# Routing each half of the tokens on its own, and two engines on one modulation

## The chip, the cores and the metric

The kernel runs on one core of a Trainium2 chip. The metric is device time in microseconds (us); the time before is the median of three runs. The core's engines each work through a queue of their own in order and meet at semaphores: TensorE (PE) multiplies matrices, VectorE (DVE) and ScalarE (ACT) work elementwise, GpSimd (POOL) and SyncE (SP) start transfers here.

## What is computed

Two decoder layers over 256 tokens of 1024 features, each a token mixer and a channel mixer, between RMS norms modulated by a condition vector. The change lies in the channel mixer of the second layer, a mixture of eight experts of which each token takes two:

```python
def _moe(h, w_router, b_router, w_gu, w_down):
    logits = (h @ w_router).astype(jnp.float32) + b_router.astype(jnp.float32)
    top_vals, top_idx = lax.top_k(logits, TOP_K)
    top_w = jax.nn.softmax(top_vals, axis=-1)
    ...
    for e in range(N_EXPERTS):
        out = out + gates[..., e:e + 1].astype(h.dtype) * _swiglu(h, w_gu[e], w_down[e])
```

Here h = RMSNorm(x) * (1 + scale) + shift, with scale and shift of the layer's modulation.

## The kernel before

The 256 tokens lie as two halves of 128 rows (`TC` = 2, index c). All weights pass through a ring of six 1 MB buffers: SP starts a load as soon as the buffer's last reader has increased `freed`. Each piece is split into an upper part in a rounded format (ACT, `ehi`, signal `hi_done`) and a lower rest (DVE, `elo`, L1626, signal `freed`), and PE multiplies upper by upper, upper by lower and lower by upper.

Ahead of the experts lies the router. PE turns x (`turn_rows`, L2290) and multiplies it by the modulated router weights (`route`, L2295), both halves into bank 0 of PSUM; one signal, `lg_mm`, says that both are there. DVE scales the logits (L1634, after a reciprocal at L1185 for each half), compares each expert with each other (`level` L1640, `above` L1642, L1644, L1646), sums to a rank (L1647) and marks the members (L1648, signal `member_ok`) and the first and second choice (`one`, L1650). PE counts the members ahead of each token (L2318, L2319, signal `pos_mm`); from that DVE works out the row in the expert's list (`over` L1654, `place` L1655 and L1656, `chosen` L1657, `row_f` L1659), and a 0/1 matrix `sel0` for each half that picks the tokens of expert 0 (L1662, L1665, signal `sel0_ok`). Up to `sel0` each DVE instruction works on both halves at once, or the two halves stand directly behind each other, and a helper `link` lets the next one wait for the one before.

PE then multiplies the normalised rows by `sel0` (`picked`, L2329): eight groups of 128 feature columns, two to a PSUM bank (banks 1, 2, 3, 7), each the sum over both halves. `e_x01` tells that the first two groups of four are there, `e_xT` that all four are. ACT modulates the eight groups (`x_first`, L1006: times scale plus shift) into `xe32` and rounds four at a time into `xe_hi` (L1010); DVE takes the rest (`x_lo`, L1701).

DVE's queue behind `sel0` is, in this order: three instructions to `diff` (L1667 to L1669, signal `wt_a`), the lists for POOL (`row_in`, `row_out`), the number of visits (`n_last`, signal `visit_ok`), then `elo(0, 0)`, `x_lo(0, 0)`, `gate_rows` (L1258), `x_lo(0, 1)`, `elo(0, 1)`, `elo(0, 2)`. ACT waits for `wt_a` and takes an exponential (L997) before the first `x_first`. PE's first visit takes `xe_hi` of piece 0 (L2372), then `xe_lo` (L2380), then the lower part of the weights (L2384), and so on piece by piece (L2379, L2380, L2384). Then come seven more visits of the same kind, each over 18 pieces. `keep_clock` (L1923) is a number of matmuls without use for the result, and `gate_spread` (L1962) four large ones that spread a gate over the rows.

Of the kernel before, what the change touches and what calls it, by code (L numbers as in the profile page):

```python
# [83 lines left out]
def trunk(nc, x_d, c_d, pos_d, ada_w, ada_b, norm_g, sb_w_in, sb_w_out, mla_w_in, mla_g_q, mla_w_q_up,  # L84
# [83 lines left out]
    with ctx:  # L168
# [231 lines left out]
        sel0_ok = sem("sel0_ok")  # L400
# [201 lines left out]
        def _(act):  # L602
# [396 lines left out]
            def x_first(b):  # L999
                for a in range(4):  # L1000
# [8 lines left out]
                act.wait_ge(e_t, b + 1)  # L1009
                act.activation(xe_hi[:, 4 * b:4 * b + 4, :], xe32[:, 4 * b:4 * b + 4, :], ACT.Copy).then_inc(e_xhi, 1)  # L1010
# [112 lines left out]
        def _(dve):  # L1123
# [505 lines left out]
            for c in range(TC):  # L1629
                rms(6, c)  # L1630
            dve.wait_ge(lg_mm, 1)
            dve.wait_ge(bias_ok, 1)
            for c in range(TC):
                ins = dve.scalar_tensor_tensor(lg[:, c, :], ps[:, 0, c * LW:c * LW + E], rstd[:, 6, c:c + 1], lg_add[:, :],  # L1634
                                               ALU.mult, ALU.add)
            link(ins)
            other = lg[:, :, :].unsqueeze(2).broadcast_to([P, TC, E, E])
            own = lg[:, :, :].unsqueeze(3).broadcast_to([P, TC, E, E])
            for c in range(TC):
                dve.tensor_tensor(level[:, c, :, :], other[:, c, :, :], own[:, c, :, :], ALU.is_ge)  # L1640
            for c in range(TC):
                ins = dve.tensor_tensor(above[:, c, :, :], other[:, c, :, :], own[:, c, :, :], ALU.is_gt)  # L1642
            link(ins)
            link(dve.tensor_tensor(level[:, :, :, :], level[:, :, :, :],  # L1644
                                   earlier[:, :, :].unsqueeze(1).broadcast_to([P, TC, E, E]), ALU.mult))
            link(dve.tensor_tensor(above[:, :, :, :], above[:, :, :, :], level[:, :, :, :], ALU.max))  # L1646
            link(dve.tensor_reduce(rank[:, :, :], above[:, :, :, :], AX.X, ALU.add))  # L1647
            dve.tensor_scalar(member[:, :, :], rank[:, :, :], 2.0, None, ALU.is_lt).then_inc(member_ok, 1)  # L1648
            for r in range(2):
                ins = dve.tensor_scalar(one[:, r, :, :], rank[:, :, :], float(r), None, ALU.is_equal)  # L1650
            link(ins)
            dve.wait_ge(pos_mm, 1)
            where = ps[:, 0, 256:256 + TC * E].rearrange("p (c e) -> p c e", c=TC)
            dve.tensor_scalar(over[:, :, :], where, float(CAP), float((E - 1) * CAP), ALU.is_ge, ALU.mult)  # L1654
            link(dve.tensor_tensor(place[:, :, :], where, row_of[:, :].unsqueeze(1).broadcast_to([P, TC, E]), ALU.add))  # L1655
            link(dve.tensor_tensor(place[:, :, :], place[:, :, :], over[:, :, :], ALU.add))  # L1656
            link(dve.tensor_tensor(chosen[:, :, :, :], one[:, :, :, :],  # L1657
                                   place[:, :, :].unsqueeze(1).broadcast_to([P, 2, TC, E]), ALU.mult))
            link(dve.tensor_reduce(row_f[:, :, :], chosen[:, :, :, :], AX.X, ALU.add))  # L1659
            dve.wait_ge(consts, 11)  # L1660
            for c in range(TC):
                ins = dve.tensor_scalar(sel0[:, c, :], slot_no[:, :], row_f[:, 0, c:c + 1], None, ALU.is_equal)  # L1662
            link(ins)
            for c in range(TC):
                ins = dve.scalar_tensor_tensor(sel0[:, c, :], slot_no[:, :], row_f[:, 1, c:c + 1], sel0[:, c, :],  # L1665
                                               ALU.is_equal, ALU.add).then_inc(sel0_ok, 1)
# [850 lines left out]
```

## Time and profile before

| what | us |
| --- | --- |
| median of the runs (818.07 to 818.16) | 818.12 |
| the profiled execution's own time | 818.32 |
| its span, first to last instruction | 816.8 |
| route's last matmul to the first picked one, about | 418.0 to 422.95 |
| the first matmul of the first visit | 426.62 |

The span is cut into stretches by the times of the instructions; the profile gives for each the busy time of the engines, and for each instruction start, duration and what it waited for. PE's busy time counts pipelined matmuls whole, so the starts tell more than the busy share.

### The profile page before, as it was taken

The page shows a single profiled execution, that of the slowest core. Times are in us where ns is not written, and L with a number is a line of the kernel's source. Part 1 is how long each engine was busy: PE and PEld are TensorE (multiplying, and loading weights), DVE is VectorE, ACT ScalarE, POOL GpSimd, SP SyncE. Part 2 cuts the span into 40 slices and gives each one's busy share as a digit, 9 for nine tenths or more (in the row PEclk, how much of TensorE's full clock was granted, in tenths as well). Part 3 has the DMA queues.
Part 4 walks back from the last instruction along what each step waited for, and adds up shares of the span by engine and source line. Part 5 has one row for each costly group of instructions (what it writes and reads, how often), then busy time and mean ns, then how long its engine had stood idle before and what let it go on. Part 6 is the DMA issues. An engine that isn't in the chain of part 4 may idle for free.

```text
span 816.8 us, 12490 instructions
## 1 busy us (share of the span) xinstructions
PE 793.8 (97%) x4680; PEld 707.5 (87%) x4680; DVE 692.5 (85%) x586; ACT 542.4 (66%) x575; POOL 47.2 (6%) x54
## 2 busy tenths in 40 slices
PE   4999999999999999999999999999999999999995
PEld 4999788999999888999888888888888888888884
DVE  4898798789989986878479898988989898898998
ACT  5447846534344334667388897978788797878875
POOL 1000020020000300000011000000000000000120
PEclk9999999999999999999999999999999999999998
DMA  8999676599999996499929999999999999999992
GB/s 335 422 424 380 247 285 231 197 363 350 360 374 402 349 381 263 136 383 420 420 68 400 426 393 415 351 424 359 404 400 359 412 353 426 353 411 392 367 408 79
DMA packets 46793, 284.31 MB, mean 348 GB/s; under 512 B 6028, under 2 KB 6031, under 8 KB 21156
## 3 DMA queue, kind: packets, MB, share of 16 engines
q1 hardware_dynamic: 41002, 269.06, 84.1%
q0 software_dynamic: 3584, 12.60, 4.0%
q10 hardware_dynamic: 2170, 2.13, 0.8%
q8 instruction: 26, 0.43, 0.2%
q14 instruction: 11, 0.09, 0.0%
HBM read 258.09 MB, written 25.17 MB: 347 GB/s over the span
## 4 chain that ended last, share of the span: by engine, by line
PE 82%; DVE 6%; issue 4%; ACT 4%; DMA 2%; POOL 1%; SPq 0%; DVEq 0%; ACTq 0%; POOLq 0%
PE ps L2384 9%; PE ps L2380 8%; PE ps L2379 8%; PE ps L1870 7%; PE ps L1874 7%; PE ps L1878 7%; PE ps L2396 4%; PE ps L2395 4%; PE ps L2400 4%; PE ps L1808 3%; PE ps L1806 3%; PE ps L1807 3%; DVE w_lo L1134 2%; DVE acc L1174 2%; PE ps L1825 1%
## 5 line engine op out<-in xcount | busy, mean ns | idle before, releaser
L1626 DVE TENSOR_TENSOR w_lo<-ring,w_hi 128x2048 fp32r<-128x2048 f32 (+1 forms) x96 | 209.9, 2200 | 29.7 <-ACT w_hi L969 29.4
L623 ACT ACTIVATE w_hi<-ring 128x2048 fp32r<-128x2048 f32 (+1 forms) x56 | 106.4, 1900 | 135.3 <-PE ps L1878 80.0
L969 ACT ACTIVATE w_hi<-ring 128x2048 fp32r<-128x2048 f32 (+1 forms) x96 | 174.9, 1839 | 8.8 <-PE ps L2384 8.8
L1134 DVE TENSOR_TENSOR w_lo<-ring,w_hi 128x2048 fp32r<-128x2048 f32 (+1 forms) x56 | 129.8, 2320 | 34.4 <-ACT w_hi L623 34.2
L1870 PE MATMUL ps<-hT,w_hi 128*128 128x256 f32 x480 | 116.9, 280 | 0.2 <-ACT hT L725 0.2
L1874 PE MATMUL ps<-hT,w_hi 128*128 128x256 f32 x480 | 116.5, 279 | 0.0
L1878 PE MATMUL ps<-hT,w_lo 128*128 128x256 f32 x480 | 116.4, 279 | 0.0
L1626 DVE TENSOR_TENSOR m_lo<-ring,m_hi 128x1536 fp32r<-128x1536 f32 (+1 forms) x48 | 92.7, 1930 | 2.3 <-ACT m_hi L969 1.9
L2380 PE MATMUL ps<-w_hi,xe_lo 128*128 128x512 f32 (+1 forms) x256 | 92.3, 376 | 0.0
L2379 PE MATMUL ps<-w_hi,xe_hi 128*128 128x512 f32 (+1 forms) x224 | 85.1, 380 | 0.0
L1870 PEld LDWEIGHTS ps<-hT,w_hi 128*128 128x128 f32 x480 | 82.6, 188 | 0.5 <-issue 0.4
L1878 PEld LDWEIGHTS ps<-hT,w_lo 128*128 128x128 f32 x480 | 82.4, 188 | 0.0
L969 ACT ACTIVATE m_hi<-ring 128x1536 fp32r<-128x1536 f32 (+1 forms) x48 | 78.0, 1624 | 6.6 <-PE ps L2384 5.6
L1874 PEld LDWEIGHTS ps<-hT,w_hi 128*128 128x128 f32 x480 | 82.3, 187 | 0.0
L1153 DVE SCALAR_TENSOR_TENSOR acc<-ring,cond,acc 128x2048 f32<-128x2048 f32 x28 | 68.8, 2458 | 0.9
L2384 PE MATMUL ps<-w_lo,xe_hi 128*128 128x512 f32 (+1 forms) x256 | 65.2, 376 | 0.1
L2380 PEld LDWEIGHTS ps<-w_hi,xe_lo 128*128 128x128 f32 x256 | 48.1, 188 | 7.3
L2384 PEld LDWEIGHTS ps<-w_lo,xe_hi 128*128 128x128 f32 x256 | 47.3, 188 | 8.1 <-DVE w_lo L1626 0.5
L2395 PE MATMUL ps<-w_hi,eT_hi 128*128 128x512 f32 x128 | 51.4, 402 | 0.0
L2396 PE MATMUL ps<-w_hi,eT_lo 128*128 128x512 f32 x128 | 50.1, 392 | 0.0
L2379 PEld LDWEIGHTS ps<-w_hi,xe_hi 128*128 128x128 f32 x224 | 42.1, 188 | 6.0
L2380 PE MATMUL ps<-m_hi,xe_lo 128*128 128x384 f32 (+1 forms) x128 | 46.5, 363 | 0.0
(418 smaller groups left out, 1462.9 us busy)
## 6 DMA issues: line engine op xcount, KB each, us to landing
ring<-in_moe_w_gu SPq DMA_DIRECT2D x64, 1024.0 KB, 6.7
ring<-in_ada_w SPq DMA_DIRECT2D x48, 1024.0 KB, 7.4
ring<-in_moe_w_down SPq DMA_DIRECT2D x32, 1024.0 KB, 7.3
ring<-in_moe_w_gu SPq DMA_DIRECT2D x32, 768.0 KB, 7.6
ring<-in_ffn_w_gu SPq DMA_DIRECT2D x22, 1024.0 KB, 6.3
ring<-in_sb_w_in SPq DMA_DIRECT2D x12, 1024.0 KB, 9.2
ring<-in_moe_w_down SPq DMA_DIRECT2D x16, 768.0 KB, 6.6
ring<-in_ffn_w_down SPq DMA_DIRECT2D x11, 1024.0 KB, 6.9
```

The lines of the kernel that those rows point to most:

```text
L623: act.activation(split_of(m)[0][:, 0:cols_n], ring[n % R][:, 0:cols_n], ACT.Copy).then_inc(hi_done, 1)
L969: act.activation(m_hi[k % NB][:, 0:n_c], ring[(N0 + k) % R][:, 0:n_c], ACT.Copy).then_inc(hi_done, 1)
L1134: dve.tensor_tensor(split_of(m)[1][:, 0:cols_n], ring[n % R][:, 0:cols_n], split_of(m)[0][:, 0:cols_n].bitcast(F32), ALU.subtract).then_in ...
L1626: dve.tensor_tensor(m_lo[k % NB][:, 0:n_c], ring[(N0 + k) % R][:, 0:n_c], m_hi[k % NB][:, 0:n_c].bitcast(F32), ALU.subtract).then_inc(free ...
L1870: return pe.matmul(at(f), bh[:, k, f * P:(f + 1) * P], hT_hi[:, k0 + k, :], start=(begin and k == 0 and f % 2 == 0), stop=False, skip_grou ...
L1874: return pe.matmul(at(f), bh[:, k, f * P:(f + 1) * P], hT_lo[:, k0 + k, :], start=False, stop=stop, skip_group_check=True)
L1878: return pe.matmul(at(f), bl[:, k, f * P:(f + 1) * P], hT_hi[:, k0 + k, :], start=False, stop=stop, skip_group_check=True)
L2379: pe.matmul(o, xe_hi[:, 2 * q + h, :], bh[:, h, s, :], start=q + h == 0, stop=False)
L2380: pe.matmul(o, xe_lo[:, 2 * q + h, :], bh[:, h, s, :], start=False, stop=False)
L2384: ins = pe.matmul(ps[:, 2 * j + s, 0:gw[j]], xe_hi[:, 2 * q + h, :], bl[:, h, s, :], start=False, stop=q == 3 and h == 1)
L2395: pe.matmul(o, eT_hi[:, f, :], bh[:, h, :], start=f == 0, stop=False)
L2396: pe.matmul(o, eT_lo[:, f, :], bh[:, h, :], start=False, stop=False)
```

## The change

The logits of half 1 get a bank of their own (bank 6), and `lg_mm`, `member_ok` and `pos_mm` count once for each half. DVE's single chain becomes two chains of half the width (`compared`, `ranked`, `placed_at`, `selected`), interleaved by hand in the order shown. PE works out the positions of half 0 ahead of `gate_spread` and those of half 1 behind it; its filling matmuls go from 3 and 5 to 2 and 3. PE picks all eight groups from half 0 first, then adds half 1. Behind its last `sel0` DVE waits for `e_xT` 1 and modulates groups 2 and 3 of the eight; ACT does the other six, and waits for DVE's two (`x23_ok`) ahead of the first `xe_hi`.

```diff
@@ -997,7 +997,7 @@
             act.activation(wt[:, 1, :], diff[:, :], ACT.Exp).then_inc(wt_ok, 1)
             def x_first(b):
-                for a in range(4):
+                for a in range(4 if b else 2):
                     if a == 0:
                         act.wait_ge(e_x01, b + 1)
                     if a == 2:
@@ -1007,6 +1007,8 @@
                                          ACT.Identity, scale=scale[:, 3, k:k + 1], bias=shift[:, 3, k:k + 1])
                 ins.then_inc(e_t, 1)
                 act.wait_ge(e_t, b + 1)
+                if b == 0:
+                    act.wait_ge(x23_ok, 1)
                 act.activation(xe_hi[:, 4 * b:4 * b + 4, :], xe32[:, 4 * b:4 * b + 4, :], ACT.Copy).then_inc(e_xhi, 1)
             def x_half(n, b):
@@ -1626,44 +1628,57 @@
                 dve.tensor_tensor(m_lo[k % NB][:, 0:n_c], ring[(N0 + k) % R][:, 0:n_c],
                                   m_hi[k % NB][:, 0:n_c].bitcast(F32), ALU.subtract).then_inc(freed, 1)
-            for c in range(TC):
+            def compared(c):
+                own_lg = lg[:, c, :].unsqueeze(2).broadcast_to([P, E, E])
+                other_lg = lg[:, c, :].unsqueeze(1).broadcast_to([P, E, E])
                 rms(6, c)
-            dve.wait_ge(lg_mm, 1)
-            dve.wait_ge(bias_ok, 1)
-            for c in range(TC):
-                ins = dve.scalar_tensor_tensor(lg[:, c, :], ps[:, 0, c * LW:c * LW + E], rstd[:, 6, c:c + 1], lg_add[:, :],
-                                               ALU.mult, ALU.add)
-            link(ins)
-            other = lg[:, :, :].unsqueeze(2).broadcast_to([P, TC, E, E])
-            own = lg[:, :, :].unsqueeze(3).broadcast_to([P, TC, E, E])
-            for c in range(TC):
-                dve.tensor_tensor(level[:, c, :, :], other[:, c, :, :], own[:, c, :, :], ALU.is_ge)
-            for c in range(TC):
-                ins = dve.tensor_tensor(above[:, c, :, :], other[:, c, :, :], own[:, c, :, :], ALU.is_gt)
-            link(ins)
-            link(dve.tensor_tensor(level[:, :, :, :], level[:, :, :, :],
-                                   earlier[:, :, :].unsqueeze(1).broadcast_to([P, TC, E, E]), ALU.mult))
-            link(dve.tensor_tensor(above[:, :, :, :], above[:, :, :, :], level[:, :, :, :], ALU.max))
-            link(dve.tensor_reduce(rank[:, :, :], above[:, :, :, :], AX.X, ALU.add))
-            dve.tensor_scalar(member[:, :, :], rank[:, :, :], 2.0, None, ALU.is_lt).then_inc(member_ok, 1)
-            for r in range(2):
-                ins = dve.tensor_scalar(one[:, r, :, :], rank[:, :, :], float(r), None, ALU.is_equal)
-            link(ins)
-            dve.wait_ge(pos_mm, 1)
-            where = ps[:, 0, 256:256 + TC * E].rearrange("p (c e) -> p c e", c=TC)
-            dve.tensor_scalar(over[:, :, :], where, float(CAP), float((E - 1) * CAP), ALU.is_ge, ALU.mult)
-            link(dve.tensor_tensor(place[:, :, :], where, row_of[:, :].unsqueeze(1).broadcast_to([P, TC, E]), ALU.add))
-            link(dve.tensor_tensor(place[:, :, :], place[:, :, :], over[:, :, :], ALU.add))
-            link(dve.tensor_tensor(chosen[:, :, :, :], one[:, :, :, :],
-                                   place[:, :, :].unsqueeze(1).broadcast_to([P, 2, TC, E]), ALU.mult))
-            link(dve.tensor_reduce(row_f[:, :, :], chosen[:, :, :, :], AX.X, ALU.add))
-            dve.wait_ge(consts, 11)
-            for c in range(TC):
-                ins = dve.tensor_scalar(sel0[:, c, :], slot_no[:, :], row_f[:, 0, c:c + 1], None, ALU.is_equal)
-            link(ins)
-            for c in range(TC):
-                ins = dve.scalar_tensor_tensor(sel0[:, c, :], slot_no[:, :], row_f[:, 1, c:c + 1], sel0[:, c, :],
-                                               ALU.is_equal, ALU.add).then_inc(sel0_ok, 1)
+                dve.wait_ge(lg_mm, c + 1)
+                dve.wait_ge(bias_ok, 1)
+                link(dve.scalar_tensor_tensor(lg[:, c, :], ps[:, (0, 6)[c], 0:E], rstd[:, 6, c:c + 1], lg_add[:, :],
+                                              ALU.mult, ALU.add))
+                dve.tensor_tensor(level[:, c, :, :], other_lg, own_lg, ALU.is_ge)
+                link(dve.tensor_tensor(above[:, c, :, :], other_lg, own_lg, ALU.is_gt))
+                link(dve.tensor_tensor(level[:, c, :, :], level[:, c, :, :], earlier[:, :, :], ALU.mult))
+            def ranked(c):
+                link(dve.tensor_tensor(above[:, c, :, :], above[:, c, :, :], level[:, c, :, :], ALU.max))
+                link(dve.tensor_reduce(rank[:, c, :], above[:, c, :, :], AX.X, ALU.add))
+                dve.tensor_scalar(member[:, c, :], rank[:, c, :], 2.0, None, ALU.is_lt).then_inc(member_ok, 1)
+                for r in range(2):
+                    ins = dve.tensor_scalar(one[:, r, c, :], rank[:, c, :], float(r), None, ALU.is_equal)
+                link(ins)
+            def placed_at(c):
+                dve.wait_ge(pos_mm, c + 1)
+                where = ps[:, 0, 256 + c * E:256 + (c + 1) * E]
+                dve.tensor_scalar(over[:, c, :], where, float(CAP), float((E - 1) * CAP), ALU.is_ge, ALU.mult)
+                link(dve.tensor_tensor(place[:, c, :], where, row_of[:, :], ALU.add))
+            def selected(c):
+                link(dve.tensor_tensor(place[:, c, :], place[:, c, :], over[:, c, :], ALU.add))
+                link(dve.tensor_tensor(chosen[:, :, c, :], one[:, :, c, :],
+                                       place[:, c, :].unsqueeze(1).broadcast_to([P, 2, E]), ALU.mult))
+                link(dve.tensor_reduce(row_f[:, :, c], chosen[:, :, c, :], AX.X, ALU.add))
+                dve.wait_ge(consts, 11)
+                link(dve.tensor_scalar(sel0[:, c, :], slot_no[:, :], row_f[:, 0, c:c + 1], None, ALU.is_equal))
+                dve.scalar_tensor_tensor(sel0[:, c, :], slot_no[:, :], row_f[:, 1, c:c + 1], sel0[:, c, :],
+                                         ALU.is_equal, ALU.add).then_inc(sel0_ok, 1)
+            compared(0)
+            ranked(0)
+            compared(1)
+            placed_at(0)
+            ranked(1)
+            selected(0)
+            placed_at(1)
+            selected(1)
+            dve.wait_ge(e_xT, 1)
+            for k in (2, 3):
+                ins = dve.tensor_scalar(xe32[:, k, :], ps[:, 2, (k % 2) * P:(k % 2 + 1) * P], scale[:, 3, k:k + 1],
+                                        shift[:, 3, k:k + 1], ALU.mult, ALU.add)
+            ins.then_inc(x23_ok, 1)
             link(dve.tensor_tensor(gap[:, :, :], one[:, 1, :, :], one[:, 0, :, :], ALU.subtract))
             link(dve.tensor_tensor(gap[:, :, :], gap[:, :, :], lg[:, :, :], ALU.mult))
             dve.tensor_reduce(diff[:, :], gap[:, :, :], AX.X, ALU.add).then_inc(wt_a, 1)
@@ -2292,7 +2307,7 @@
             def route(c, ks):
                 for k in ks:
-                    ins = pe.matmul(ps[:, 0, c * LW:(c + 1) * LW].rearrange("p (r e) -> p r e", e=E), xT32[:, c, k, :],
+                    ins = pe.matmul(ps[:, (0, 6)[c], 0:LW].rearrange("p (r e) -> p r e", e=E), xT32[:, c, k, :],
                                     wr_mod[:, k, :].unsqueeze(1).broadcast_to([P, LW // E, E]),
                                     start=(k == 0), stop=(k == DC - 1))
                 return ins
@@ -2304,24 +2319,26 @@
             route(0, range(4))
             turn_rows(1)
             pe.wait_ge(xr_d, 1)
-            route(0, range(4, DC))
+            route(0, range(4, DC)).then_inc(lg_mm, 1)
             pe.wait_ge(xr_a, 2)
             route(1, range(4))
             pe.wait_ge(xr_d, 2)
             route(1, range(4, DC)).then_inc(lg_mm, 1)
-            keep_clock(3, 5)
-            gate_spread(3, 4)
-            pe.wait_ge(member_ok, 1)
-            for c in range(TC):
+            def positions(c):
+                pe.wait_ge(member_ok, c + 1)
                 o = ps[:, 0, 256 + c * E:256 + (c + 1) * E]
                 if c:
                     pe.matmul(o, ones_r[:, :], member[:, 0, :], start=True, stop=False)
-                ins = pe.matmul(o, before_r[:, :], member[:, c, :], start=(c == 0), stop=True)
-            ins.then_inc(pos_mm, 1)
+                pe.matmul(o, before_r[:, :], member[:, c, :], start=(c == 0), stop=True).then_inc(pos_mm, 1)
+            keep_clock(2, 5)
+            positions(0)
+            gate_spread(3, 4)
+            positions(1)
             for c in range(TC):
                 ins = pe.matmul(ps[:, 6, 0:E], ones_r[:, :], member[:, c, :], start=(c == 0), stop=(c == TC - 1))
             ins.then_inc(count_mm, 1)
-            keep_clock(5, 7)
+            keep_clock(3, 7)
             pe.wait_ge(xhat_done, TC * 4)
@@ -2331,14 +2348,12 @@
                                  skip_group_check=True)
             pe.wait_ge(sel0_ok, 1)
-            for k in range(2):
+            for k in range(DC):
                 picked(0, k)
             pe.wait_ge(sel0_ok, 2)
             for b in range(2):
                 for a in range(4):
                     k = 4 * b + a
-                    if k >= 2:
-                        picked(0, k)
                     ins = picked(1, k)
                     if a == 1:
                         ins.then_inc(e_x01, 1)
```

## Rows read from the trace of the kernel before

**Rows 1.** Windows: busy time (instructions) of each engine, granted TensorE clock, DMA share, GB/s.
```profile
426.80:431.40 4.60, 4.60 (x20) 3.48 (x19) 4.37 (x5) 4.55 (x7) 3.69 (x4) 1.00 0.85 203
431.50:800.00 368.50, 368.48 (x1783) 316.40 (x1784) 329.90 (x215) 302.81 (x273) 17.58 (x20) 1.00 0.98 389
```

**Rows 2.** Chain that ended last, into the first visit: start, us, what.
```profile
429.27 2.21 DVE w_lo L1626
...
431.52 1.20 PE ps L2384 x4
```

**Rows 3.** Timeline of PE, router: start, us, line, tiles, count, idle before.
```profile
415.21 2.82 PE L2295 MATMUL ps<-wr_mod,xT 128*128 128x96 f32 x24
417.86 0.86 PE L1923 MATMUL ps<-ones 128*128 128x128 f32 x6
418.56 1.88 PE L1962 MATMUL ps<-acc,ones 128*128 128x512 f32 x4
...
422.95 3.81 PE L2329 MATMUL ps<-sel,xhat 128*128 128x128 f32 x32 [0.63 <-DVE sel L1665]
```

**Rows 4.** Timeline of DVE, from the reciprocal of half 1 to the picks' matrices.
```profile
417.03 0.16 DVE L1185 RECIPROCAL rstd<-rstd 128x1 f32<-128x1 f32 x1 [0.79 <-ACT rstd L636]
418.12 0.36 DVE L1634 SCALAR_TENSOR_TENSOR lg<-ps,rstd,lg_add 128x8 f32<-128x8 f32 x2 [0.92 <-PE ps L2295]
418.51 0.36 DVE L1640 TENSOR_TENSOR level<-lg 128x64 f32<-128x64 f32 x2
...
419.18 0.29 DVE L1644 TENSOR_TENSOR level<-level,earlier 128x128 f32<-128x128 f32 x1
...
420.23 0.25 DVE L1650 TENSOR_SCALAR one<-rank 128x16 f32<-128x16 f32 x2
420.99 0.17 DVE L1654 TENSOR_SCALAR over<-ps 128x16 f32<-128x16 f32 x1 [0.51 <-PE ps L2319]
...
421.27 0.18 DVE L1656 TENSOR_TENSOR place<-place,over 128x16 f32<-128x16 f32 x1
...
421.94 0.48 DVE L1662 TENSOR_SCALAR sel<-slot_no,row_f 128x128 f32<-128x128 f32 x2
422.45 0.61 DVE L1665 SCALAR_TENSOR_TENSOR sel<-slot_no,row_f,sel 128x128 f32<-128x128 f32 x2
```

**Rows 5.** Timeline of VectorE behind the picks' matrices.
```profile
422.99 0.17 DVE L1667 TENSOR_TENSOR gap<-one 128x16 f32<-128x16 f32 x1
...
424.07 2.28 DVE L1626 TENSOR_TENSOR w_lo<-ring,w_hi 128x2048 fp32r<-128x2048 f32 x1
426.51 0.69 DVE L1701 TENSOR_TENSOR xe_lo<-xe,xe_hi 128x512 fp32r<-128x512 f32 x1 [0.16 <-ACT xe_hi L1010]
427.12 1.22 DVE L1258 TENSOR_TENSOR gate<-ps,gate 128x1024 f32<-128x1024 f32 x1
```

**Rows 6.** Timeline of ACT at the modulation.
```profile
423.66 0.20 ACT L997 ACTIVATE wt<-diff 128x2 f32<-128x2 f32 x1 [1.33 <-DVE diff L1669]
424.12 1.70 ACT L1006 ACTIVATE xe<-ps,shift,scale 128x128 f32<-128x128 f32 x4 [0.26 <-PE ps L2329]
425.85 0.63 ACT L1010 ACTIVATE xe_hi<-xe 128x512 fp32r<-128x512 f32 x1
426.39 1.49 ACT L1006 ACTIVATE xe<-ps,shift,scale 128x128 f32<-128x128 f32 x4
```

**Rows 7.** Groups by line of DVE, other tensor-scalar instructions that read PSUM: busy us, mean ns.
```profile
L1206 DVE TENSOR_SCALAR t<-ps,scale,shift 128x256 f32<-128x256 f32 x10 | 5.0, 537 | 0.5 <-PE ps L1933 0.5
...
L1371 DVE TENSOR_SCALAR ang<-ps,pos_f 128x32 f32<-128x32 f32 x4 | 0.7, 244 | 0.0
```

**Rows 8.** Windows of the end of the span, columns as in the first group.
```profile
809.00:811.00 2.00, 0.00 (x0) 0.00 (x0) 2.00 (x4) 1.48 (x5) 0.00 (x0) 1.00 0.00 0
811.00:812.00 1.00, 0.00 (x0) 0.00 (x0) 0.96 (x3) 0.45 (x3) 0.00 (x0) 0.52 0.00 0
```

More of the change, by code:

```diff
@@ L399, in trunk @@
         s_blank, blank_ok = sem("s_blank"), sem("blank_ok")
-        sel0_ok = sem("sel0_ok")
+        sel0_ok, x23_ok = sem("sel0_ok"), sem("x23_ok")
         sel_ok, sel_mm, selT_ok = sem("sel_ok"), sem("sel_mm"), sem("selT_ok")
```

## The prediction

> **What bounds the kernel now.** I read the windows first. From 431.5 to 800 us PE is busy for the whole stretch at the full granted clock (1.00, the 2.4 GHz level), and the list of PE's waits has none in it [rows 1]. So the visits that follow the router have no slack: what reaches PE later at 431.5 ends later at the end of the span, and what reaches it earlier is kept. The load ring is not the bound, though its engines are 0.98 busy, since PE never waits for it.
>
> The chain of waits, read backwards from 431.5, shows who sets that moment: PE's lower product of the second weight piece starts at 431.52, right behind DVE's `elo(0, 1)`, which ended at 431.48 [rows 2]. The start of the first visit at 426.62 decides less than it seems: PE works through 20 instructions there in 4.60 us [rows 1] and then stands for DVE. The question for the change is when DVE finishes `elo(0, 1)`, not when the picks are ready.
>
> The timelines give the order. Route's 24 instructions run from 415.21 to 418.03, the picks from 422.95 to 426.76 [rows 3]. DVE works from 418.12 to 423.06 on the router [rows 4], then with hardly a gap: `diff` and the lists from 422.99, `elo(0, 0)` from 424.07, `x_lo(0, 0)` at 426.51, `gate_rows` at 427.12 [rows 5]. It stood for ACT only 0.16 us there, and 0.24 us ahead of `x_lo(0, 1)` (428.34, where `gate_rows` ends, to 0.69 ahead of the 429.27 of [rows 2]). ACT starts modulating at 424.12, 0.46 behind the exponential [rows 6].
>
> **The change, part by part.** Prices of DVE: two linked `lg` take 0.39, so one 0.25; four 64-wide compares take 0.67, which is three of 0.14 and a linked one of 0.25 (the whole chain on half the width: 0.25 a step, where 128 wide takes 0.32); two narrow `one` take 0.25, so 0.08 and 0.17; `over` and `place` 0.28; the three steps to `row_f` 0.67; the two halves of `sel0` 0.28 and 0.35 each [rows 4]. A linked step adds 0.03.
>
> *Half 0.* The eighth of route's 24 instructions completes half 0: 415.21 + 7 x 0.11 + 0.28 = 416.26 [rows 3]; with 0.10 to DVE, `compared(0)` starts at 416.36. It costs 0.25 + 0.14 + 0.25 + 0.25 = 0.89, `ranked(0)` 0.25 + 0.25 + 0.08 + 0.08 + 0.20 = 0.86: 418.11. All of it lies in time in which DVE waited for route's end (0.92 us ahead of `lg`) and for the reciprocal (0.79) [rows 4].
>
> *Half 1, interleaved.* The reciprocal of half 1 is now queued behind `ranked(0)`: 418.11 + 0.20 = 418.31 instead of 417.03. It holds up ACT's second normalised half by some 0.4 us, which only the picks need, three us later: no cost. Then `compared(1)` 0.89, `placed_at(0)` 0.28, `ranked(1)` 0.86: 420.34. `selected(0)` is 0.67 + 0.31 + 0.35, so `sel0` of half 0 is complete at 421.67, against 422.80 before. `placed_at(1)` and `selected(1)` follow, and half 1 is complete at 423.20, against 423.06. More instructions on half the width give back nothing in sum; only half 0 is early.
>
> *PE.* Fillers of 0.117 each [rows 3]: two (four instructions) end at 418.33, positions of half 0 take 0.12, `gate_spread` 1.72 to 420.17; the members of half 1 are there at 420.15; positions and counts 0.47, three fillers 0.70: 421.38. PE is ready, and picks at 421.67 + 0.15 = 421.82. The picks are 0.114 apart ((3.81 - 0.28) / 31) [rows 3]. Half 0 takes 16, so half 1 is wanted at 423.64 and is there at 423.20: hidden. `e_x01` comes at 424.2, `e_xT` 1 after 24 instructions at 421.82 + 23 x 0.114 + 0.28 = 424.72, `e_xT` 2 at 425.63, 1.1 us earlier than before. That is the gain on PE.
>
> *The added wait.* DVE is done with `sel0` at 423.20 and now stands for `e_xT` 1 until 424.82: 1.62 us of nothing. Queued behind it are the two new instructions, `diff`, for which ACT waits ahead of all its modulation, and the whole run up to `elo(0, 1)`, for which PE waits. That is the weak place of the change.
>
> *The two new instructions* are tensor-scalar reads of 128 columns of PSUM. None stands in the trace. The same operation takes 0.537 on 256 columns and 0.244 on 32 [rows 7]; on a line between them 0.37, and with a start 0.08 ahead of the end of the one before, 0.287 from start to start: 0.57 for two. From below 0.20 from start to start (128 columns out of SBUF, `sel0`'s pair of 0.48 less 0.28 [rows 4]), from above 0.45 (256 columns): 0.40 to 0.90. I take 0.57, since 128 lies between measured widths of the same operation.
>
> *Sum on DVE.* 424.82 + 0.57 = 425.39 for the first `gap`, 422.99 before: 2.40 late. From there to `elo(0, 0)` 1.08 as before (424.07 - 422.99 [rows 5]): 426.47. The run from there has no gap left: `elo` 2.20, `x_lo` 0.61, `gate_rows` 1.14, `x_lo` 0.61 (each its duration less 0.08 [rows 5]): `elo(0, 1)` starts at 431.03 and ends at 433.31. Before it ended at 431.48. The two waits for ACT that it swallows (0.40) and the overlaps of 0.08 are why 2.40 shrinks to **1.83 us late**.
>
> *Is ACT later still?* `diff` reaches it 0.67 after the first `gap` (423.66 - 422.99): 426.06. Modulation starts at some 426.2, two instructions 0.86 [rows 6], `xe_hi` at 427.05 to 427.7 (426.48 before), the other four 1.52 behind it, second `xe_hi` done at 429.75. DVE wants them at 428.67 and 430.42. So the saving of 0.84 us on ACT and its later start are both covered by DVE; with DVE's run on time they would decide.
>
> *PE's own path.* `xe_hi` at 427.7, first products 0.92, then a stand until `x_lo(0, 0)` at 429.4, 16 instructions of 0.23 to 433.1, and 0.2 of waiting for `elo(0, 1)`. The late point is DVE's. POOL's lists, the loads that `elo(0, 0)` releases and the number of visits also move by 2.4; they have other work behind and ahead of them until the second visit.
>
> Against the profiled execution: span 816.8 + 1.8 = 818.6; with the 1.5 around the span 820.1. The median of the runs is 0.2 below that execution, so **820.0 us**.
>
> Of the new reads, the Trainium skill's VectorE: DVE Perf Modes (the errata section on SBUF-source operations) has 120 cycles plus the columns out of PSUM, by which 128 columns would be 0.26 us (an estimate from its table) and the sum 1.6 late. It would give 0.39 for 256 columns where the row has 0.537 [rows 7], so the row decides.
>
> **Rivals.** (a) *Not slower: DVE's order isn't binding.* What is left then is ACT's path: `e_x01` at 424.2, two modulations, `x23_ok` at 425.5, `xe_hi` from 425.6 instead of 425.85: 0.25 faster, 817.9. It decides where `elo(0, 1)` can start by 429.2, which needs the first `gap` by 423.56 (5.64 us of work lie between), so `e_xT` 1 some 1.8 us before my 424.72, at 422.9. For it: PE could pick from 421.38, but that is only 0.44 of the 1.8. Against it: DVE's half steps would have to cost a third less.
>
> (b) *PE's clock falls.* PE now stands from 425.6 to 427.8 and again from 428.7 to 429.4. At the end of the span PE has no matmul from 809 on; the clock reads 1.00 up to 811 and 0.52 in the next us, half clock, the 1.2 GHz level [rows 8]. So a stand of little more than 2 us was followed by the fall there; mine is 2.1 and then work. At half clock the 16 instructions behind 429.4 take 7.3 us instead of 3.7: 3.4 more past DVE's point, some 823.4, more if it lasts. Against it: two stretches of work break the idle. The Trainium skill's TensorE: Matmul & The Clock Gate (Why this matters for your kernels) warns of idle gaps between bursts of matmuls; the row at the end agrees that idleness costs the clock.
>
> (c) *Later slack gives it back.* 1.8 late at 431.5, but 818.1 in the end. Rows 1 speak against it: no wait of PE up to 800.
>
> **How the numbers follow.** Two per mille, 1.64 us, is about what a measurement here can tell from no change. The forecast, late by DVE's queue: 0.80. Its bounds: 0.17 less or 0.33 more for the new reads, 0.44 less if the picks start with PE's floor at 421.38, 0.3 more if the half steps cost a tenth more: 1.2 to 2.5, 819.3 to 820.6. Its sum is near the limit of 1.64, so of the 0.80 I put 0.62 above it and 0.18 within. (b) 0.08, slower; (a) 0.06 and (c) 0.04, both within; faster by some way not seen 0.02. Slower 0.70, same 0.28, faster 0.02. The range leaves out (a), (c) and most of (b): 818.9 to 821.0, a little wider than the bounds.
>
> **What would show it.** A timeline with `sel0` of half 0 near 421.7 and picks near 421.8 shows the halves right; DVE idle for about 1.6 us ahead of two tensor-scalars of 0.37 released by the picks, the added wait; `elo(0, 1)` ending near 433.3 with PE's lower product at its heels, the sum. Wrong it is if PE's lower product starts by 432, if the windows near 428 show a granted clock below 1.00, or if PE's start moves and the span does not.

## The result, and the profile after

The kernel after takes 820.55 us (median of 7 runs, 819.00 to 821.36) against 818.07 for the kernel before (7 runs, 817.78 to 818.18): a ratio of 1.0029, 95% interval 1.0020 to 1.0038. It is slower by 2.48 us, where the forecast (820.0 against 818.12) has 1.88. The profiled execution took 820.55, with a span of 819.0.

This execution comes to the router 0.87 us earlier than that of before: the fillers behind `route` start at 416.99, in [rows 3] at 417.86. The same kernel once more (below) has them at 417.94, so this shift belongs to the execution and not to the change. Absolute times of two traces are therefore not compared; all that follows is measured from the start of these fillers. From there PE's lower product of the second piece started 431.52 - 417.86 = 13.66 us later in the kernel before [rows 2, 3]. This distance is called D below.

Timeline of DVE in the kernel after (start, us, line, tiles, count, idle before):

```profile
420.43 0.35 DVE L1666 SCALAR_TENSOR_TENSOR sel<-slot_no,row_f,sel 128x128 f32<-128x128 f32 x1
...
421.90 0.35 DVE L1666 SCALAR_TENSOR_TENSOR sel<-slot_no,row_f,sel 128x128 f32<-128x128 f32 x1
423.88 0.73 DVE L1679 TENSOR_SCALAR xe<-ps,scale,shift 128x128 f32<-128x128 f32 x2 [1.63 <-PE ps L2346]
424.53 0.17 DVE L1682 TENSOR_TENSOR gap<-one 128x16 f32<-128x16 f32 x1
...
425.62 2.28 DVE L1628 TENSOR_TENSOR w_lo<-ring,w_hi 128x2048 fp32r<-128x2048 f32 x1
...
430.15 2.28 DVE L1628 TENSOR_TENSOR w_lo<-ring,w_hi 128x2048 fp32r<-128x2048 f32 x1
```

DVE has the first picking matrix at 420.78 and the second at 422.25, and then does nothing for 1.63 us, released by PE's picks. Only behind the two new reads come `gap`, the lists and the first `elo` (425.62), which in [rows 5] followed the matrices at once. The second `elo` ends at 432.43.

Timeline of ACT in the kernel after:

```profile
425.20 0.20 ACT L997 ACTIVATE wt<-diff 128x2 f32<-128x2 f32 x1 [3.30 <-DVE diff L1684]
425.31 0.79 ACT L1006 ACTIVATE xe<-ps,shift,scale 128x128 f32<-128x128 f32 x2
426.13 0.63 ACT L1012 ACTIVATE xe_hi<-xe 128x512 fp32r<-128x512 f32 x1
```

ACT modulates two groups instead of four, but stands 3.30 us for `diff`, 1.33 in [rows 6]. It is relieved of work and held up by the same DVE.

Timeline of PE in the kernel after:

```profile
416.99 0.64 PE L1938 MATMUL ps<-ones 128*128 128x128 f32 x4
...
420.93 3.81 PE L2346 MATMUL ps<-sel,xhat 128*128 128x128 f32 x32 [0.18 <-DVE sel L1666]
426.94 1.19 PE L2387 MATMUL ps<-w_hi,xe_hi 128*128 128x512 f32 x4 [2.20 <-ACT xe_hi L1012]
428.55 1.59 PE L2395 MATMUL ps<-w_hi,xe_lo 128*128 128x512 f32 x4 [0.43 <-DVE xe_lo L1716]
429.95 1.91 PE L2399 MATMUL ps<-w_lo,xe_hi 128*128 128x512 f32 x4
...
433.92 1.07 PE L2399 MATMUL ps<-w_lo,xe_hi 128*128 128x512 f32 x4
```

D is 433.92 - 416.99 = 16.93, that is 3.27 more than before, where the forecast has 1.83. DVE was done with `elo(0, 1)` at 432.43; PE came 1.49 later. The four products at 429.95 take 1.91, a row further down 1.07. Windows of the kernel after (columns as in [rows 1]; the granted clock is the third number from the right):

```profile
428.00:429.00 1.00, 0.57 (x3) 0.41 (x3) 1.00 (x2) 0.97 (x3) 0.86 (x1) 1.00 0.00 0
429.00:430.00 1.00, 1.00 (x5) 0.77 (x4) 1.00 (x2) 1.00 (x1) 0.83 (x1) 0.56 1.17 147
430.00:431.00 1.00, 1.00 (x4) 0.81 (x3) 1.00 (x2) 0.98 (x2) 0.70 (x2) 0.50 0.71 238
431.00:432.00 1.00, 1.00 (x4) 0.80 (x3) 1.00 (x1) 0.99 (x2) 1.00 (x1) 0.50 1.10 344
432.00:433.00 1.00, 1.00 (x5) 0.74 (x4) 1.00 (x2) 1.00 (x3) 1.00 (x1) 0.73 0.95 205
433.00:434.00 1.00, 1.00 (x6) 0.82 (x5) 1.00 (x1) 1.00 (x2) 0.69 (x2) 1.00 0.83 315
434.50:800.00 365.50, 365.50 (x1772) 313.96 (x1771) 326.03 (x214) 298.07 (x267) 16.17 (x20) 1.00 0.98 391
```

PE stood for 2.20 and for 0.43 us, and its clock then fell to 0.50, the 1.2 GHz level, for some 3.4 us. From 434.5 to 800 PE is busy throughout, as in [rows 1]: nothing later gives the loss back. From the fillers to the end of the span this execution takes 819.0 - 416.99 = 402.0 us, that of before 816.8 - 417.86 = 398.9, so 3.1 of the 3.27 are still there at the end. Its time is only 2.2 longer because it came to the router 0.87 earlier.

So two causes are to be told apart: DVE's queue, with the wait ahead of everything the first visit needs, and the clock behind PE's stand.

### The profile page after: what moved, and what is told of

Read it like the earlier page. It is cut to its first block, busy times and chain, and to the rows that moved or that the text cites. A ratio compares the mean times of both kernels' runs of the same rounds, so it can differ in the third digit from the quotient of the medians.

```text
span 819.0 us, 12492 instructions
## 1 busy us (share of the span) xinstructions
PE 793.9 (97%) x4674; PEld 707.3 (86%) x4674; DVE 695.3 (85%) x599; ACT 541.8 (66%) x573; POOL 47.1 (6%) x54
## 4 chain that ended last, share of the span: by engine, by line
PE 81%; DVE 7%; issue 5%; ACT 3%; DMA 2%; POOL 1%; SPq 0%; DVEq 0%; ACTq 0%; POOLq 0%
PE ps L2395 9%; PE ps L2399 9%; PE ps L2394 8%; PE ps L1885 7%; PE ps L1889 7%; PE ps L1893 7%; PE ps L2411 4%; PE ps L2410 4%; PE ps L2415 4%; PE ps L1823 3%; PE ps L1822 3%; PE ps L1821 3%; DVE w_lo L1136 2%; DVE acc L1176 2%; PE ps L1840 1%
```

## The experiments

Each median stands beside that of the kernel before on the same chip. D is from the profiled execution.

| kernel | median, before (us) | ratio, 95% interval | D, more than 13.66 |
| --- | --- | --- | --- |
| after, first time | 820.55, 818.07 | 1.0029, 1.0020 to 1.0038 | 16.93, +3.27 |
| after once more | 820.27, 818.29 | 1.0024, 1.0015 to 1.0033 | 15.51, +1.85 |
| fillers in the stand | 820.00, 818.14 | 1.0024, 1.0014 to 1.0034 | 15.50, +1.84 |
| halves alone | 818.22, 818.14 | 1.0005, 0.9996 to 1.0014 | 13.66, 0.00 |
| two engines alone | 820.49, 818.14 | 1.0026, 1.0016 to 1.0037 | 17.16, +3.50 |
| reads behind the lists | 819.10, 818.14 | 1.0012, 1.0003 to 1.0021 | 14.41, +0.75 |
| wait alone | 820.22, 818.29 | 1.0023, 1.0012 to 1.0033 | 14.88, +1.22 |
| longer wait | 821.78, 818.29 | 1.0041, 1.0027 to 1.0055 | 16.39, +2.73 |
| another order | 818.55, 818.29 | 1.0001, 0.9992 to 1.0010 | 13.04, -0.62 |
| rows first | 817.71, 817.99 | 0.9997, 0.9988 to 1.0006 | 13.03, -0.63 |
| before, rows first | 818.05, 817.99 | 1.0000, 0.9991 to 1.0009 | 13.66, 0.00 |
| parts | 817.89, 817.99 | 1.0000, 0.9991 to 1.0009 | 12.22, -1.44 |

**Fillers in the stand.** Nine of the filling matmuls stand between the picks and the first visit of the kernel after.

```diff
+            keep_clock(9, 0)
             pe.wait_ge(visit_ok, 1)
```

> The changed kernel with nine fillers on TensorE (bank 0, free by then) between the picks and the first visit, some 2.1 us, so that TensorE has work while it would stand for xe_hi. Nothing else moves. Theory A (two causes: VectorE's queue makes its lower part of piece 1 late by 1.8 us, and the stand lets TensorE's clock fall, which adds 1.6 more at the same place): the granted clock stays 1.00 from 429 to 433, TensorE's lower product of piece 1 follows VectorE's elo(0, 1) within 0.1 us instead of 1.65 us behind it, and the time is 1.0 to 1.8 us above the kernel before, with a spread of its runs like that of the kernel before (some 0.4 us). Rival B (the half clock only fills time in which TensorE would wait for VectorE anyway): as the changed kernel, 2.5 us above the kernel before. Rival C (the fall has another cause than the stand): the clock falls here too.

Timeline of PE with the fillers:

```profile
418.01 0.64 PE L1938 MATMUL ps<-ones 128*128 128x128 f32 x4
...
427.95 1.19 PE L2388 MATMUL ps<-w_hi,xe_hi 128*128 128x512 f32 x4 [0.18 <-ACT xe_hi L1012]
429.57 1.20 PE L2396 MATMUL ps<-w_hi,xe_lo 128*128 128x512 f32 x4 [0.43 <-DVE xe_lo L1716]
...
433.51 1.20 PE L2400 MATMUL ps<-w_lo,xe_hi 128*128 128x512 f32 x4
```

The stand of 2.20 shrinks to 0.18 (the second, 0.43, stays), the clock reads 1.00 from the fillers behind `route` to 811, and D is 1.84 more than before. DVE's queue alone makes the forecast's 1.83. The median stays 1.86 above before, a little over the expected 1.0 to 1.8, and the runs spread from 819.35 to 820.96, not over some 0.4. The fillers bring no gain that shows beside the kernel after (1.86 above before here, 1.98 for the kernel after in its second set of runs).

**The kernel after once more**, unchanged.

> The changed kernel itself once more, beside the others on one chip, to have its time and the spread of its runs next to those of the kernel with fillers (1.9 us above the kernel before, clock held). Theory A, two causes: 2.0 to 2.6 us above the kernel before, with a wider spread than the kernel before; the part above 1.9 is the clock's share on the average, since the fall need not cost the same in each execution. Rival B: the same 1.9 us, and the fall in the first profile was chance.

Timeline of PE in this execution:

```profile
417.94 0.64 PE L1938 MATMUL ps<-ones 128*128 128x128 f32 x4
...
427.87 1.18 PE L2387 MATMUL ps<-w_hi,xe_hi 128*128 128x512 f32 x4 [2.17 <-ACT xe_hi L1012]
429.51 1.19 PE L2395 MATMUL ps<-w_hi,xe_lo 128*128 128x512 f32 x4 [0.46 <-DVE xe_lo L1716]
430.54 1.09 PE L2399 MATMUL ps<-w_lo,xe_hi 128*128 128x512 f32 x4
...
433.45 1.19 PE L2399 MATMUL ps<-w_lo,xe_hi 128*128 128x512 f32 x4
```

The same kernel with the same stand (2.17 and 0.46) keeps its clock: the four products take 1.09, not 1.91, and D is 15.51. The fall belongs to the execution, not to the kernel, and where it comes it costs 16.93 - 15.51 = 1.42. So the clock held with the fillers doesn't show that the fillers held it. The median, 1.98 above before, lies between what theory A (2.0 to 2.6) and rival B (1.9) expected.

**Halves alone.** The two new reads and the wait go, ACT modulates all eight groups again.

```diff
-            dve.wait_ge(e_xT, 1)
-            for k in (2, 3):
...
-            ins.then_inc(x23_ok, 1)
...
-                for a in range(4 if b else 2):
+                for a in range(4):
...
-                if b == 0:
-                    act.wait_ge(x23_ok, 1)
```

> The change without its second part: the router by halves stays, ScalarE modulates all eight groups, VectorE has no wait for the picks. Theory A: VectorE is done with sel0 0.14 us later than before and goes straight on; ScalarE's first modulation waits for e_x01 some 0.2 us later than before; so elo(0, 1) ends 0.1 to 0.3 us later than in the kernel before, counted from route, no stand of TensorE, no fall of the clock: 0.1 to 0.3 us slower than the kernel before if both reach the router at the same time, and up to 0.9 us less if the changed program reaches it earlier each time, as it did in its profile. Rival D (the half-width chains themselves cost): 1 us or more slower.

Timelines of ACT, then PE, of the halves alone:

```profile
424.33 1.51 ACT L1006 ACTIVATE xe<-ps,shift,scale 128x128 f32<-128x128 f32 x4 [0.40 <-PE ps L2339]
425.87 0.63 ACT L1010 ACTIVATE xe_hi<-xe 128x512 fp32r<-128x512 f32 x1
```

```profile
421.82 3.81 PE L2339 MATMUL ps<-sel,xhat 128*128 128x128 f32 x32 [0.18 <-DVE sel L1664]
426.63 1.18 PE L2380 MATMUL ps<-w_hi,xe_hi 128*128 128x512 f32 x4 [1.00 <-ACT xe_hi L1010]
...
431.54 1.21 PE L2392 MATMUL ps<-w_lo,xe_hi 128*128 128x512 f32 x4
```

The picks start 1.1 us earlier, as the halves promise, and D does not move at all. ACT starts at 424.33 (424.12 in [rows 6]): its first two groups now come behind all sixteen picks of half 0. Its four groups take 1.51 instead of 1.70, since no pick is waited for between them, and `xe_hi` starts at 425.87 beside 425.85. PE only stands longer.

**Two engines alone.** The reads and the wait on the router of the kernel before; ACT takes two of its first four groups and waits for DVE's two, as in the kernel after.

```diff
+            dve.wait_ge(e_xT, 1)
+            for k in (2, 3):
+                ins = dve.tensor_scalar(xe32[:, k, :], ps[:, 2, (k % 2) * P:(k % 2 + 1) * P], scale[:, 3, k:k + 1],
+                                        shift[:, 3, k:k + 1], ALU.mult, ALU.add)
+            ins.then_inc(x23_ok, 1)
             link(dve.tensor_tensor(gap[:, :, :], one[:, 1, :, :], one[:, 0, :, :], ALU.subtract))
```

> The second part of the change alone, in the router of the kernel before: VectorE waits for e_xT 1 behind sel0 and modulates groups 2 and 3. Theory A: picks at 422.95 as before, e_xT 1 at 425.0, two instructions of 0.57 us together, so the first gap some 2.6 us later than before and elo(0, 1) 2.0 us later: 820.1 us, 2.0 above the kernel before; TensorE stands some 1.2 us ahead of the first visit. Whether the clock falls in a stand of this length is open: 820.1 without, up to 821.7 with. Rival D: if the halves are what costs, this is within 0.3 us of the kernel before.

Timelines of DVE, then PE, of the two engines alone:

```profile
424.88 0.73 DVE L1671 TENSOR_SCALAR xe<-ps,scale,shift 128x128 f32<-128x128 f32 x2 [1.95 <-PE ps L2336]
...
431.15 2.29 DVE L1628 TENSOR_TENSOR w_lo<-ring,w_hi 128x2048 fp32r<-128x2048 f32 x1
```

```profile
417.74 0.86 PE L1930 MATMUL ps<-ones 128*128 128x128 f32 x6
...
434.90 1.07 PE L2391 MATMUL ps<-w_lo,xe_hi 128*128 128x512 f32 x4
```

DVE stands 1.95 us and its second `elo` ends 433.44 - 417.74 = 15.70 behind the fillers, 2.1 later than before (431.48 - 417.86 = 13.62). PE comes 434.90 - 433.44 = 1.46 behind it. That is the clock again, in windows of this execution:

```profile
430.00:432.00 2.00, 2.00 (x7) 1.52 (x6) 2.00 (x3) 1.98 (x2) 1.53 (x2) 0.50 1.03 180
432.00:434.00 2.00, 2.00 (x8) 1.58 (x7) 2.00 (x2) 1.99 (x4) 2.00 (x1) 0.66 0.99 303
```

PE's stands ahead of it were 1.28 and 0.46, shorter than those that kept the clock above. This execution took 821.76; the seven others 819.49 to 820.67.

**Reads behind the lists.** The same two reads and their wait stand behind `n_last`, so `diff` and the lists no longer queue behind them.

```diff
             dve.tensor_scalar(n_last[:, :], count_f[:, :], float(E - 1), None, ALU.add).then_inc(visit_ok, 1)
+            dve.wait_ge(e_xT, 1)
+            for k in (2, 3):
...
+            ins.then_inc(x23_ok, 1)
```

> The changed kernel with VectorE's wait and its two modulations moved behind diff, the lists and the number of visits (1.08 us of work that the wait then covers), still ahead of elo(0, 0). Theory A: ScalarE's exponential no longer waits for the picks, xe_hi of the first half ends some 0.25 us earlier than before, elo(0, 0) starts 1.3 us later and elo(0, 1) ends 0.75 us later than before, TensorE stands about 0.7 us, the clock stays: 0.7 us above the kernel before, or level with it if the program reaches the router earlier. If the wait's place in the queue did not matter: as the changed kernel, 2.5 above.

DVE now stands 0.55, and D is 0.75 above before, to the hundredth as forecast. `elo` still queues behind the reads; what is saved is the work that was ready ahead of them.

**Wait alone.** The halves alone, with the wait and without the reads; then the kernel after with a **longer wait**, for all eight groups.

```diff
+            dve.wait_ge(e_xT, 1)
             link(dve.tensor_tensor(gap[:, :, :], one[:, 1, :, :], one[:, 0, :, :], ALU.subtract))
```

> The halves alone (ScalarE modulates all eight groups) with VectorE's wait for e_xT 1 put back at its place, but none of the work behind it: what the wait costs without the two modulations. Theory A: the first gap starts at 424.8 in the times of the kernel before instead of 425.4, elo(0, 1) ends 1.25 us later than before: 819.4 us with the clock held, 0.6 below the changed kernel, and some tenths more where the clock falls in the stand (2.2 us, as in the changed kernel). Rival: it is the two modulations, not the wait, that cost: within 0.3 of the kernel before.

```diff
-            dve.wait_ge(e_xT, 1)
+            dve.wait_ge(e_xT, 2)
             for k in (2, 3):
```

> The changed kernel with VectorE waiting for e_xT 2 (all eight groups) instead of e_xT 1, 0.91 us later; nothing else differs. Theory A: everything behind the wait moves by those 0.91 us, elo(0, 1) too, TensorE stands 3.1 us: 0.9 us above the changed kernel, 2.8 above the kernel before with the clock held and up to 4.5 with it down. Rival: if ScalarE's path and not VectorE's queue sets the end, less than 0.5 us above the changed kernel, since ScalarE has work of 0.8 us that it can do meanwhile.

Timelines of DVE, then PE, of the wait alone:

```profile
424.37 0.18 DVE L1676 TENSOR_TENSOR gap<-one 128x16 f32<-128x16 f32 x1 [1.63 <-PE ps L2340]
```

```profile
417.48 0.64 PE L1932 MATMUL ps<-ones 128*128 128x128 f32 x4
...
432.36 1.20 PE L2393 MATMUL ps<-w_lo,xe_hi 128*128 128x512 f32 x4
```

D moves by 1.22 and 2.73, for 1.25 and 2.8 expected. With the clock held, one wait without any work costs two thirds of the whole loss (1.22 of 1.85), the reads 0.63 more, and 0.89 of further stand of DVE (2.52 instead of 1.63) costs 0.88. Timeline of PE, then a window, of the longer wait:

```profile
428.34 1.19 PE L2387 MATMUL ps<-w_hi,xe_hi 128*128 128x512 f32 x4 [3.09 <-ACT xe_hi L1012]
```

```profile
430.00:432.00 2.00, 2.00 (x9) 1.66 (x10) 2.00 (x3) 2.00 (x2) 1.39 (x3) 1.00 0.84 115
```

A stand of 3.09 us kept the clock in this execution (820.91), and the other four took 821.73 to 822.40. The runs of the wait alone fall into 819.23 to 819.82 (four, the profiled one with its clock at 1.00 among them) and 820.63 to 821.03 (four). That gap of 1.4 is the price of the fall found above. The upper four have no profile, but the granted clock averaged over the whole span is known for each run: 0.995 in all of the upper four and 0.996 or 0.997 in the lower four. In the longer wait it is 0.994 or 0.995 in the other four runs and 0.996 in the profiled one; in the kernel after it is 0.995 or less in five of the first seven runs, the profiled one among them, and in the three slowest of the later eleven. All this agrees with a fall in these executions and doesn't show it: 0.995 also stands at a few runs of the kernel before, and at the profiled run with the fillers, whose clock held here.

**Another order.** Could the halves be turned into a gain? On the halves alone, PE picks six groups of half 0 first and the other two behind the first four of half 1, and DVE takes `elo(0, 1)` ahead of `x_lo(0, 1)` and `gate_rows`. Then **rows first**: GpSimd also starts the load of the next visit's rows ahead of the write of this visit's result (PE waits for that write, later). The kernel **before with rows first** is its control.

```diff
-            for k in range(DC):
+            for k in range(6):
                 picked(0, k)
...
             x_lo(0, 0)
-            gate_rows(3, 4)
-            x_lo(0, 1)
             elo(0, 1)
+            x_lo(0, 1)
+            gate_rows(3, 4)
```

> A version meant to beat both: the halves alone, without VectorE's wait and modulation; of half 0 only six groups are picked ahead of half 1, so that the first four groups are complete earlier (e_xT 1 some 0.3 us earlier than with the halves alone); and VectorE does elo(0, 1) directly behind x_lo(0, 0), with x_lo(0, 1) and gate_rows behind it, since TensorE wants the second half of the tokens' features only after piece 1. Theory A: xe_hi ends 0.3 us earlier, TensorE goes from x_lo(0, 0) through 16 products without a stand, and its lower product of piece 1 starts at 430.9 to 431.0 instead of 431.52: 0.5 to 0.6 us faster than the kernel before. If the end of elo(0, 1) is not the point that decides: level with the kernel before.

```diff
+                pool.wait_ge(e_xT, 2 * i + 2)
+                pool.dma_start(xe_in[:, :], x_rows.rearrange("(v p) n -> v p n", p=P)[i + 1]).then_inc(s_xe, 16)
                 pool.wait_ge(e_y, i + 1)
...
                 pool.wait_ge(s_y, 16 * i + 16)
-                pool.wait_ge(e_xT, 2 * i + 2)
```

> The version with the new order (halves alone, six groups of half 0 first, elo(0, 1) ahead of x_lo(0, 1) and gate_rows), in whose profile TensorE reached its lower product of piece 1 by 0.6 us earlier counted from route, and then stood for xe_in, the load of the second visit's rows, so that nothing was left at the end. Here GpSimd issues that load ahead of the write of the visit's result instead of behind it and its landing (TensorE waits for the write later, so that the buffer stays safe). If that stand ate the gain: no wait of TensorE for xe_in, 0.5 to 0.6 us faster than the kernel before. If the gain went elsewhere: level with it.

> The kernel before with GpSimd's new order of load and write alone: a control. In the kernel before TensorE has no wait for xe_in, so the load's time is covered: level with the kernel before, within 0.2 us. Faster by 0.5 us or more would mean that the load was in the way already.

D falls by 0.62, as expected, and the time does not fall (0.26 above before). List of PE's waits behind the router, in another order:

```profile
PE ps L2362 <- DMA xe_in<-x_rows: 0.2, 1, 0.2
```

The rows of the second visit come 0.2 too late, a load for which PE did not wait before. At the lower product of the fifth piece 0.4 of the 0.62 is left; from the second visit on PE is level with before. With rows first this wait is gone. The span from the fillers to its end is then 816.1 - 417.55 = 398.55 us against 398.94 before, so this execution keeps 0.4 of the 0.63 to the end; the rest goes at the fourth and fifth piece. The median lies 0.28 below before, half of what was expected, and its interval holds 1, so a gain of this size isn't shown by the times. The control is level (+0.06).

**Parts.** On rows first, the first four groups of every visit are modulated and rounded, and their rest taken, in two parts of two, and in the first visit `diff`, the lists and the exponential move behind them.

```diff
-            x_lo(0, 0)
-            elo(0, 1)
+            x_lo(0, 0)
+            x_lo(0, 1)
+            link(dve.tensor_tensor(gap[:, :, :], one[:, 1, :, :], one[:, 0, :, :], ALU.subtract))
...
+            elo(0, 1)
+            x_lo(0, 2)
```

> On top of the version with the load first: the first half of the features is rounded and its rest taken in two parts of two groups (in all visits), so that TensorE can start on two groups; the instructions to diff, the lists and ScalarE's exponential stand behind the first modulations instead of ahead of elo(0, 0). By the same reckoning of queues: the first product starts some 1.1 us earlier than in the new order, VectorE's first x_lo ends with it, and the lower product of piece 1 follows 12.0 us behind the router's fillers instead of 13.0 there and 13.7 in the kernel before: 1.5 to 1.7 us faster than the kernel before. If the extra instructions in the seven later visits cost (ScalarE and VectorE 0.2 us each a visit, with TensorE the bound): no more than 0.3 us of it lost.

D falls by 1.44, for 1.7 expected, and the time is level with before instead of 1.5 to 1.7 faster. Timelines of PE, then DVE, of the parts:

```profile
429.55 1.07 PE L2402 MATMUL ps<-w_lo,xe_hi 128*128 128x512 f32 x4
...
433.08 1.20 PE L2402 MATMUL ps<-m_lo,xe_hi 128*128 128x512 f32 x4 [0.66 <-DVE m_lo L1630]
```

```profile
430.75 2.28 DVE L1630 TENSOR_TENSOR m_lo<-ring,m_hi 128x2048 fp32r<-128x2048 f32 x1
434.01 2.29 DVE L1630 TENSOR_TENSOR w_lo<-ring,w_hi 128x2048 fp32r<-128x2048 f32 x1 [0.99 <-ACT w_hi L969]
```

PE reaches the third piece early and stands 0.66 for its lower rest; the product starts 433.08 - 417.33 = 15.75 behind the fillers, in rows first 433.31 - 417.55 = 15.76. The expected gain is lost one piece later, to DVE, and DVE's next piece waits for ACT. From the fillers to its end the span is 816.2 - 417.33 = 398.87, 0.1 below before. No version here beats the kernel before by more than can be measured.

## Why the prediction was right, and where it was short

*Halves.* Right. Shifted by the 0.87, `sel0` of half 0 was due at 420.80 and ended at 420.78; the picks were due at 420.95 and began at 420.93. That the early picks bring nothing by themselves was left to DVE's wait in the forecast; the halves alone show that it also holds without the wait (D 0.00), since ACT's `xe_hi` comes no earlier.

*The added wait.* Right in place and size: 1.62 forecast, 1.63 measured. Alone it is worth 1.22, the reads behind it 0.63.

*The two new reads.* A little short: 0.57 from the first read to `gap` in the forecast, 424.53 - 423.88 = 0.65 measured, within the bounds of 0.40 to 0.90. The picks' signal came 0.07 earlier than worked out, which makes up for it. The Trainium skill's VectorE: DVE Perf Modes (the errata section on SBUF-source operations) gives 0.26 for such a read, an estimate from its table; the 0.65 for two here, 0.33 each from start to start, is against it, as the row of 256 columns was.

*The sum on DVE.* Right: `elo(0, 1)` was due at 433.31 - 0.87 = 432.44 and ended at 432.43, and where the clock held, D grew by 1.84 and 1.85 for 1.83. ACT and PE stood where they were expected: `xe_hi` at 426.13 (426.18), PE's stands until 426.94 (426.9) and 428.55 (428.5).

*Rival (b), the clock.* This is the step that failed: it was put as one case against the forecast, at 0.08 and 823.4, and a clock below 1.00 near 428 was named as a sign of being wrong. That sign came (0.56 in the window from 429.00), and yet the forecast's sum stands: the fall is a charge on top of it in a part of the executions. It came in two of the four profiles with the reads and the wait ahead of `gap` and without fillers (the kernel after twice, two engines alone, the longer wait). Its size was off too: PE came 1.49 and 1.46 behind `elo(0, 1)` instead of 3.4, because the clock is back at 1.00 by 433 and not only behind the sixteen products.

The number was helped by luck. The range was drawn to leave out most of (b). The median of 820.55 is the profiled execution itself, in which the clock fell; it lies in the range because the fall cost less than half of the price put on it, and because its early arrival at the router (0.87) took back over half of that. The median of the first seven runs lies 0.55 above the forecast and that of the eleven others 0.27; a share of executions with the fall would explain this in sign and size, and by the averaged clocks it would be up to five of the seven and three of the eleven. The eight others of the eleven have a median of 820.2, 1.9 above before, as forecast. Which executions without a profile fell isn't shown.

On such falls the Trainium skill's TensorE: Matmul & The Clock Gate (Why this matters for your kernels) warns of idle gaps between bursts of matmuls; the trace with the fall agrees (0.50 behind 2.20 us of stand), the two at 2.17 and 3.09 do not.

*Rival (a)* fell: DVE's order is binding, and even with the lists ahead of the wait D is 0.75 up. *Rival (c)* fell for losses: wherever D grew, the time grew, and where the clock held in the kernel after, the span from the fillers to its end is 1.8 longer (818.7 - 417.94 = 400.8 against 398.9) for a D of 1.85 more. For gains the reverse holds: another order and the parts took 0.62 and 1.44 off D and kept 0.0 and 0.1 to the end of the span, as the load of the second visit's rows and DVE's next piece were waiting behind it. The forecast's first paragraph said that what reaches PE earlier at 431.5 is kept; that half of the sentence was wrong. Rows first kept a part, 0.4 of 0.63.

## What to carry to other kernels

Before work is handed to a second engine, read that engine's queue: a wait put at its head delays all that stands behind it, and here 0.7 us of relieved ACT (1.51 to 0.79 for its first groups) was paid with 1.63 us of idle DVE and 0.65 of its work. A moment that sets the end when it comes late need not do so when it comes early; look for what is next, a load or the same engine's next piece, before you count a gain. And a stand of PE that may lower its clock is a term to add at a part of its price, not a separate case.

## What the runs showed of the hardware

The granted clock did not follow the length of PE's stand: it fell to 0.50 behind 2.20 and 0.43 us in one execution and held at 1.00 behind 2.17 and 0.46 us in another of the same kernel; it fell behind 1.28 and 0.46 us, and held behind 3.09 and 0.43. Where it fell in the kernel after, it came back some 3.4 us later, while PE worked without a pause. What decides between these cases stays open.
